# Indices of the expert rows in two halves, and two steps of the search alternating on VectorE in the prompt's mixers

## The chip, the cores and the metric

The kernel runs on one core of a Trainium2 chip. The time is that of one execution on the device, in microseconds (us); lower is better. The core has five engines with a queue each: TensorE (PE, matmuls, with PEld for its weight loads), VectorE (DVE), ScalarE (ACT), GpSimd (POOL) and SyncE (SP). They work through their queues in program order and wait for each other by semaphores. Sixteen DMA engines move data between HBM and the core's memory (SBUF); SP, ACT and POOL issue their transfers. The kernel before takes 2613.84 us, the median of 3 runs (2611.87 to 2614.37).

## The reference, cut to what matters

The kernel computes one inference step of a two-layer trunk, for 128 prompt tokens and for 256 sample tokens, with the same weights. A layer is a mixer (normalisation, one projection into four groups of heads, their mixing, an output projection) followed by a layer of single-neuron experts ("peer"). The change concerns the experts:

```python
def peer(x, w_q, sub_keys, u_tab, v_tab):
    q = (xt @ w_q).reshape(t, PEER_HEADS, 2, PEER_QDIM // 2)          # 8 heads, two halves
    s = jnp.einsum('thpc,hpkc->thpk', q, sub_keys)                    # 128 keys a half
    s_top, i_top = lax.top_k(s, PEER_TOPK)                            # 16 of 128, twice a head
    cand = s_top[:, :, 0, :, None] + s_top[:, :, 1, None, :]          # 16 x 16 sums
    cand_idx = i_top[:, :, 0, :, None] * PEER_NKEYS + i_top[:, :, 1, None, :]
    best, pos = lax.top_k(cand, PEER_TOPK)                            # the best 16
    idx = jnp.take_along_axis(cand_idx, pos, axis=-1)                 # 128 experts a token
    gate = jax.nn.softmax(best, axis=-1)
    act = gelu(einsum('ted,td->te', u_tab[idx], x))                   # a row of 1024 an expert
    return einsum('te,ted->td', gate * act, v_tab[idx])
```

Each token reads 128 rows of 1024 floats from each of two tables of 16384 rows.

## The kernel before, in words

Tokens lie on the 128 partitions, in tiles of 128: tile 0 is the prompt, tiles 1 and 2 are the samples. Four units of mixer work run one after the other: u = 0 (prompt, layer 0), 1 (samples, layer 0), 2 (prompt, layer 1), 3 (samples, layer 1). Each tile of a unit then has expert work under a number q, 0 for the prompt in layer 0, 1 and 2 for the samples, 3 for the prompt in layer 1, 4 and 5 for the samples.

**Gathers.** For each q there are a u phase and a v phase of 128 slots. `item_rows` (L548 and on) runs them on POOL's queue in one fixed order: for each slot one indirect DMA (L561) that fetches a row for each of the 128 tokens, half a megabyte, into the `ring` of RING = 12 such rows. It waits for `idx_ready` of this q before a u phase (L551), for `idxT_copied` before a v phase, and for each slot until the row 12 places earlier has been used. In a u phase DVE uses a row by one multiply-and-sum (L2039) whose result goes to `dots`; in a v phase TensorE uses it by matmuls into `pv` (L584, a helper that records all matmuls). Within a unit the order of phases is u of each tile, then v of each tile.

**Weaving.** The order of each engine's queue is written out by hand. The expert work of unit u - 1 is a list of side items, and the mixer of unit u has numbered points (`gap`) at which a given count of side items is put into every engine's queue. So the mixer of unit 1 carries the gathers of q = 0, that of unit 2 those of q = 1 and 2, that of unit 3 those of q = 3. The expert work of q = 4 and 5 runs alone at the end. In unit 0 the side items are the modulation vectors (w_mod), whose weight blocks use the ring's memory too; POOL's first wait is for the last use of these blocks. Four side steps of v rows in each sample unit stand behind the search, in the `topk0` and `topk1` gaps, the last four rows behind the transpose of tile 0's finished indices; in unit 2 twelve steps (48 rows) stand before that transpose.

**The search.** At the end of its mixer each unit has the stages `query` and `topk`. TensorE computes the queries and, for four quarters k of two heads each, the scores; ACT copies them to SBUF (`s_copied`); DVE does the rest. For each quarter `st_query` (L1926) first makes the lists: `top16` over 4 rows of 128 scores (8 rows in the sample units), that is five passes (maximum, index, replace, maximum, index: L1915, L1919, L1924), each over all rows and with a wait between passes. Then `quarter` (L1941) makes the second part: 72 candidate sums a head (L1950), `top16` over these, six small steps from positions to cells (L1960 to L1969), and for each of the two index halves marks, products and sums (L1979, L1983, L1987), each in two halves z of eight places; L1991 writes the 32 finished indices of the quarter to `idxrow`. `step()` counts an operation on a semaphore and `stepped()` gives the count to wait for. `st_topk` (L1995) converts the whole index row of a tile to integers (L2000), which is `idx_ready`; TensorE transposes it for the v gathers. DVE then loads the operand of the u phase to `pv` (L2030) and begins with its rows where the next unit's gaps put them.

SP alone loads the weight blocks (1 MB each), two buffers deep after unit 0.

## Time and profile before

| | us |
|---|---|
| median of 3 runs | 2613.84 |
| profiled execution, its own time | 2605.26 |
| its span | 2603.5 |
| POOL busy, 1540 instructions | 1454.3 |
| DVE busy | 1567.0 |
| TensorE matmuls busy | 1722.6 |
| 1536 gathers, 805.40 MB, share of the 16 DMA engines | 77.9% |

The profile's page gives busy times and shares of the span; "chain" is the work that ended last, followed back from the end, each step to what released it. In the slices the span is cut into 40 pieces of 65 us, and a digit is the busy share in tenths. In the time lines a row is a start, a duration, the engine, the line, the operation, what it writes and reads, how many were merged, and in brackets the idle time before it and what ended that. One operation's duration overlaps the next one's start where nothing is waited for.

### The profile page before, as it was taken

The numbers are of one execution on the slowest core, as the hardware profiler recorded it, in microseconds if no ns is written. First come the engines' busy times: TensorE is split into PE (matmuls) and PEld (weight loads), VectorE is DVE, ScalarE is ACT, GpSimd is POOL, SyncE is SP. The second block draws the span as 40 slices with busy tenths as digits, with TensorE's granted clock in tenths as the row PEclk, the third lists the DMA queues.
The fourth block names the chain that finished last, engine by engine and source line by source line (L and its number), as shares of the span: only waits on it lengthen the run. The fifth ranks groups of instructions, "written<-read, shape, count | busy, mean of one in ns | idle before, by whom it ended". The sixth has DMA issues, their size and how long they took to land.

```text
span 2603.5 us, 28008 instructions
## 1 busy us (share of the span) xinstructions
PE 1722.6 (66%) x10250; PEld 1054.1 (40%) x10250; DVE 1567.0 (60%) x4034; ACT 378.4 (15%) x949; POOL 1454.3 (56%) x1540
## 2 busy tenths in 40 slices
PE   7989698779963111099889798879971000088888
PEld 5858578745633011053244387756631000011111
DVE  2315999841998999921108289971599999900000
ACT  3222232031121000010111132222110000000000
POOL 0000455445656666767765646543657777777775
PEclk9989799779976555599999899969985555599999
DMA  9488699769989999999999989867989999999999
GB/s 398 174 337 338 251 421 335 260 226 353 404 356 421 420 420 420 420 354 417 401 421 420 379 353 378 279 233 277 413 328 411 420 420 420 420 419 420 413 420 369
DMA packets 249496, 959.36 MB, mean 368 GB/s; under 512 B 32400, under 2 KB 33680, under 8 KB 231568
## 3 DMA queue, kind: packets, MB, share of 16 engines
q0 software_dynamic: 221184, 805.40, 77.9%
q1 hardware_dynamic: 19584, 142.62, 13.6%
q10 hardware_dynamic: 8592, 9.56, 1.0%
q8 instruction: 82, 1.34, 0.2%
q14 instruction: 54, 0.44, 0.0%
HBM read 955.11 MB, written 2.36 MB: 368 GB/s over the span
## 4 chain that ended last, share of the span: by engine, by line
POOL 27%; DVE 24%; PE 22%; DMA 14%; issue 11%; ACT 2%; ACTq 0%; SPq 0%; POOLq 0%; DVEq 0%
POOL sb_ring L561 27%; PE pb L584 16%; DVE sb_ring L2039 10%; DMA sb_ring<-in_peer_v,sb_idxT 6%; DMA sb_ring<-in_peer_u,sb_idxu 6%; PE pv L584 5%; DVE sb_i16u L1919 1%; DMA sb_ring<-in_w_mod_blocks 1%; DVE sb_xe L1915 1%; DVE sb_big L1610 1%; DMA sb_wring<-in_w_in_blocks 1%; PE pb L587 1%; ACT sb_big L1148 1%; DVE sb_big L1983 1%; DVE sb_big L1979 1%
## 5 line engine op out<-in xcount | busy, mean ns | idle before, releaser
L561 POOL DMA_INDIRECT sb_ring<-in_peer_u,sb_idxu x768 | 725.3, 944 | 692.8 <-DVE sb_idxT L2007 281.1
L561 POOL DMA_INDIRECT sb_ring<-in_peer_v,sb_idxT x768 | 728.7, 949 | 442.6 <-issue 209.7
L2039 DVE CUSTOM_DVE_ANT_0 sb_ring<-sb_ring,pv 128x1024 f32<-128x1024 f32 x768 | 909.6, 1218 | 29.0 <-DMA sb_ring<-in_peer_u,sb_idxu 22.3
L584 PE MATMUL pv<-sb_ring,sb_wcol 128*32 128x512 f32 x3072 | 643.2, 623 | 77.3 <-DMA sb_ring<-in_peer_v,sb_idxT 69.9
L584 PE MATMUL pb<-sb_hT,sb_wring 128*128 128x256 f32 (+1 forms) x1920 | 372.9, 353 | 39.9 <-ACT sb_big L1148 26.4
L584 PEld LDWEIGHTS pb<-sb_hT,sb_wring 128*128 128x128 f32 x1920 | 319.4, 202 | 112.9 <-issue 75.1
L584 PEld LDWEIGHTS pv<-sb_ring,sb_wcol 128*32 128x32 f32 x3072 | 124.5, 111 | 538.3 <-DMA sb_ring<-in_peer_v,sb_idxT 360.9
L587 PE MATMUL pb<-sb_cst,sb_dots 128*128 128x128 f32 x6 | 2.5, 419 | 407.9 <-DVE sb_dots L2045 407.9
L584 PE MATMUL pb<-sb_big 128*128 128x128 f32 (+1 forms) x1696 | 200.6, 279 | 18.0 <-DVE sb_big L1728 14.6
L584 PEld LDWEIGHTS pb<-sb_big 128*128 128x128 f32 (+1 forms) x1696 | 190.5, 191 | 32.8 <-DVE sb_big L1728 18.8
L2076 DVE TENSOR_TENSOR sb_big<-pv,sb_big 128x512 f32<-128x512 f32 x4 | 2.7, 687 | 317.8 <-PE pv L584 317.8
L587 PEld LDWEIGHTS pb<-sb_cst,sb_dots 128*128 128x128 f32 x6 | 1.0, 161 | 410.5 <-DVE sb_dots L2045 410.5
L1148 ACT ACTIVATE sb_big<-pb 128x256 f32<-128x256 f32 (+3 forms) x192 | 72.9, 393 | 484.3 <-PE pb L584 465.1
L584 PE MATMUL pb<-sb_big,sb_cst 128*128 128x256 f32 (+5 forms) x232 | 55.3, 421 | 96.3 <-ACT sb_cinP L1148 45.0
L1908 DVE SCALAR_TENSOR_TENSOR sb_xT<-pb,sb_modT,sb_xT 128x128 f32<-128x128 f32 (+1 forms) x32 | 13.3, 417 | 148.8 <-PE pb L584 148.8
L584 PE MATMUL pb<-sb_wring,sb_hT 128*128 128x256 f32 x352 | 83.0, 395 | 28.8 <-DVE sb_cv L1606 26.6
L1915 DVE MAX8 sb_xe<-sb_dec 128x8 f32<-128x128 f32 x128 | 27.9, 280 | 97.6 <-ACT sb_cv L1148 58.5
L584 PEld LDWEIGHTS pb<-sb_wring,sb_hT 128*128 128x128 f32 x352 | 69.1, 199 | 40.8 <-issue 27.5
L584 PEld LDWEIGHTS pb<-sb_big,sb_cst 128*128 128x128 f32 (+2 forms) x232 | 40.2, 229 | 107.4 <-ACT sb_big L1148 61.4
L1728 DVE COPY_PREDICATED sb_big<-sb_lvl,pb 128x256 f32<-128x256 uint8 x60 | 29.6, 493 | 68.6 <-PE pb L584 68.6
L1148 ACT ACT_TABLE_LOAD x54 | 69.3, 1283 | 6.6 <-DVE sb_epsc L1563 4.1
L2039 DVE DVE_READ_ACCUMULATOR2_ANT sb_dots<- 128x1 f32 x768 | 63.3, 82 | 0.0
(240 smaller groups left out, 1665.3 us busy)
## 6 DMA issues: line engine op xcount, KB each, us to landing
sb_ring<-in_w_mod_blocks SPq DMA_DIRECT2D x38, 1024.0 KB, 9.0
sb_wring<-in_w_in_blocks SPq DMA_DIRECT2D x34, 1024.0 KB, 7.8
sb_wring<-in_w_q_blocks SPq DMA_DIRECT2D x26, 1024.0 KB, 8.3
sb_wring<-in_w_out_blocks SPq DMA_DIRECT2D x14, 1024.0 KB, 7.9
sb_ring<-in_peer_u,sb_idxu POOLq DMA_INDIRECT x768, 10.0
sb_ring<-in_peer_v,sb_idxT POOLq DMA_INDIRECT x768, 7.8
sb_wring<-in_w_mod_blocks SPq DMA_DIRECT2D x10, 1024.0 KB, 7.1
sb_ring<-in_w_in_blocks SPq DMA_DIRECT2D x6, 1024.0 KB, 18.3
```

The lines of the kernel that those rows point to most:

```text
L561: pool.indirect_dma_start(ring[:, j, :], None, a["tab_" + kind][l_of(q)], bass.IndirectOffsetOnAxis(ap=of, axis=0)).then_inc(rows_in[j], 16)
L584: return nc.tensor.matmul(out, lhsT, rhs, start=start, stop=stop)
L587: return nc.tensor.transpose(out, in_, ident[0:in_.shape[0], 0:in_.shape[0]])
L1148: return nc.scalar.activation(out, in_, f, **kw)
L1610: last = stt(y, cin[:, k % 2, n:n + NC], convT[:, k, n:n + 1], y, ALU.mult, ALU.add)
L1728: dve.copy_predicated(bit_columns(x, lv, d), bit_columns(bc1(lvl[:, 1 - d, lv, :], 4), lv, d), bit_columns(heads_of(pb[:, 2 + d, :]), lv, ...
L1908: stt(x, pb[:, 4 + j % 2, 0:NC], modT[:, l, 16 + j, g:g + 1], x, ALU.mult, ALU.add) \
L1915: last = dve.max(vals(r)[:, lo:lo + 8], rows(r))
L1919: last = dve.max_index(idx(r)[:, lo:lo + 8], vals(r)[:, lo:lo + 8], rows(r))
L1979: last = tt(eq[:, :, z, 0:m], bc2(at[:, :, z], m), bc1(bc1(mark[:, 0:m], 8), nh), pick)
L1983: last = tt(eq[:, :, z, 0:m], eq[:, :, z, 0:m], of[:, :, 0:m].unsqueeze(2).to_broadcast((P, nh, 8, m)), ALU.mult)
L2039: dve.tensor_tensor_reduce(out=row, in0=row, in1=pv[:, :, :].rearrange("p a b -> p (a b)"), scale=1.0, scalar=0.0, op0=ALU.mult, op1=ALU.a ...
```

## The change

The row of indices becomes ready in two halves: the first 64 slots (quarters 0 and 1) are converted on DVE right behind quarter 1, in all units, and POOL waits for them before slot 0 of a u phase and for the other half before slot 64. `top16` and `quarter` become generators that stop after each operation or small step; in the units with one tile (the prompt's, `nt == 1`) each stop of quarter k is followed by one operation of the lists of quarter k + 1, whose wait for the scores stands in front of its first operation. In all units the two halves z of marks, products and sums are counted each for itself, so that a half waits only for its own predecessor. No operation of the arithmetic is added or left out, but the conversion of each index row is two of 64 instead of one of 128.

```diff
+EARLY = SLOTS // 2
...
-                if kind == "u":
-                    pool.wait_ge(*done("idx_ready", q))
-                else:
+                if kind == "v":
                     pool.wait_ge(*done("idxT_copied", q))
                 for s in range(SLOTS):
+                    if kind == "u" and s in (0, EARLY):
+                        pool.wait_ge(*done("idx_ready", (q, s)))
...
             def top16(rows, n, vals, idx):
 
+                def counted(op, r):
+                    return op.then_inc(*step()) if r == n - 1 else op
+
                 for lo in (0, 8):
                     for r in range(n):
-                        last = dve.max(vals(r)[:, lo:lo + 8], rows(r))
-                    last.then_inc(*step())
-                    dve.wait_ge(*stepped())
+                        counted(dve.max(vals(r)[:, lo:lo + 8], rows(r)), r)
+                        found = stepped()
+                        yield
+                    dve.wait_ge(*found)
...
+            def st_query(u):
+                g, l, nt, NC, c0 = dims(u)
+                norm(u, 1)
+                for k in range(4):
+                    if k == 0 or nt == 2:
+                        for _ in lists(u, k):
+                            pass
+                    ahead = lists(u, k + 1) if nt == 1 and k < 3 else iter(())
+                    for _ in quarter(u, k):
+                        next(ahead, None)
+                    if k == 1:
                         dve.wait_ge(*stepped())
+                        for i, (q, t) in enumerate(seq_tiles(u)):
+                            dve.tensor_copy(idxu[:, t, 0:EARLY], idxrow[:, i, 0:EARLY]).then_inc(*tick("idx_ready", (q, 0)))
+                    for _ in ahead:
+                        pass
+
+            def lists(u, k):
...
+                gap(u, "query", 4 * k + 4)
+                for i in range(nt):
+                    dve.wait_ge(*done("s_copied", (u, i, k)))
+                yield from top16(lambda r: scr[r // 4][:, 4 * k + r % 4, :], 4 * nt, lambda r: v16[:, k, r, :], lambda r: i16u[:, r, :])
+                dve.tensor_copy(i16f[:, k, 0:4 * nt, :], i16u[:, 0:4 * nt, :]).then_inc(*step())
+                dve.wait_ge(*stepped())
...
+                    marked = []
                     for z, m in halves:
-                        last = tt(eq[:, :, z, 0:m], bc2(at[:, :, z], m), bc1(bc1(mark[:, 0:m], 8), nh), pick)
-                    last.then_inc(*step())
-                    dve.wait_ge(*stepped())
-                    for z, m in halves:
-                        last = tt(eq[:, :, z, 0:m], eq[:, :, z, 0:m], of[:, :, 0:m].unsqueeze(2).to_broadcast((P, nh, 8, m)), ALU.mult)
-                    last.then_inc(*step())
-                    dve.wait_ge(*stepped())
...
+                        tt(eq[:, :, z, 0:m], bc2(at[:, :, z], m), bc1(bc1(mark[:, 0:m], 8), nh), pick).then_inc(*step())
+                        marked.append(stepped())
+                        yield
+                    times = []
+                    for (z, m), made in zip(halves, marked):
+                        dve.wait_ge(*made)
+                        tt(eq[:, :, z, 0:m], eq[:, :, z, 0:m], of[:, :, 0:m].unsqueeze(2).to_broadcast((P, nh, 8, m)), ALU.mult) \
+                            .then_inc(*step())
+                        times.append(stepped())
+                        yield
...
-                dve.tensor_copy(idxu[:, t, :], idxrow[:, i, :]).then_inc(*tick("idx_ready", q))
+                dve.tensor_copy(idxu[:, t, EARLY:], idxrow[:, i, EARLY:]).then_inc(*tick("idx_ready", (q, EARLY)))
```

The small steps of `quarter` change in the same way: the wait for a step stands after the stop, in front of the next step.

## Rows read from the trace of the kernel before

**Rows 1.** The page: DMA in 40 slices, and the chain by engine.

```profile
DMA  9488699769989999999999989867989999999999
...
POOL 27%; DVE 24%; PE 22%; DMA 14%; issue 11%; ACT 2%; ACTq 0%; SPq 0%; POOLq 0%; DVEq 0%
```

**Rows 2.** POOL's time line (start us, us, ... [idle before]): first gathers; 764.68 the second's 13th.

```profile
281.56 1.08 POOL L561 DMA_INDIRECT sb_ring<-in_peer_u,sb_idxu  x1 [281.11 <-DVE sb_idxT L2007]
...
749.70 0.94 POOL L561 DMA_INDIRECT sb_ring<-in_peer_u,sb_idxu  x1 [12.49 <-DVE sb_gatew L2003]
...
764.68 0.94 POOL L561 DMA_INDIRECT sb_ring<-in_peer_u,sb_idxu  x1 [0.30 <-issue]
...
1946.41 0.94 POOL L561 DMA_INDIRECT sb_ring<-in_peer_u,sb_idxu  x1 [14.50 <-DVE sb_gatew L2003]
```

**Rows 3.** Windows: engines' busy us, TensorE's granted clock, DMA share, GB/s; others alike to 280.

```profile
260.00:270.00 10.00, 1.72 (x8) 1.16 (x7) 9.42 (x47) 1.76 (x2) 0.00 (x0) 0.71 0.00 0
```

**Rows 4.** DVE's time line in unit 0's search: first quarter, and its last row.

```profile
223.19 0.87 DVE L1915 MAX8 sb_xe<-sb_dec 128x8 f32<-128x128 f32 x4 [15.04 <-ACT sb_dec L1148]
...
228.77 0.51 DVE L1950 TENSOR_TENSOR sb_tok<-sb_xe 128x32 f32<-128x32 f32 x4
229.20 0.16 DVE L1953 COPY sb_tok<-sb_ke 128x2 f32<-128x2 f32 x1
229.27 0.18 DVE L1954 TENSOR_TENSOR sb_tok<-sb_ke 128x30 f32<-128x30 f32 x1
...
231.91 0.18 DVE L1960 TENSOR_SCALAR sb_pos<-sb_pos 128x32 uint32<-128x32 uint32 x1
232.13 0.42 DVE L1963 SCALAR_TENSOR_TENSOR sb_pos<-sb_pos 128x32 uint32<-128x32 uint32 x2
...
279.53 0.19 DVE L1991 SCALAR_TENSOR_TENSOR sb_tok<-sb_tok 128x32 f32<-128x32 f32 x1
```

**Rows 5.** ACT's time line: the copy of unit 0's scores of quarter 1.

```profile
232.39 0.60 ACT L1148 ACTIVATE sb_dec<-pb 128x512 f32<-128x512 f32 x1 [0.62 <-PE pb L584]
```

**Rows 6.** TensorE's time line: the last modulation matmuls from the ring.

```profile
254.62 1.93 PE L584 MATMUL pv<-sb_ring,sb_cinS 128*32 128x256 f32 x32
```

**Rows 7.** DVE's time line: first row operations of the three u phases, work behind the first's eighth.

```profile
287.47 1.22 DVE L2039 CUSTOM_DVE_ANT_0 sb_ring<-sb_ring,pv 128x1024 f32<-128x1024 f32 x1
...
299.43 0.19 DVE L1639 TENSOR_TENSOR sb_sca<-sb_raw,sb_lay 128x32 f32<-128x32 f32 x1
...
759.73 1.22 DVE L2039 CUSTOM_DVE_ANT_0 sb_ring<-sb_ring,pv 128x1024 f32<-128x1024 f32 x1
...
1958.42 1.22 DVE L2039 CUSTOM_DVE_ANT_0 sb_ring<-sb_ring,pv 128x1024 f32<-128x1024 f32 x1
...
1959.56 1.22 DVE L2039 CUSTOM_DVE_ANT_0 sb_ring<-sb_ring,pv 128x1024 f32<-128x1024 f32 x1
```

**Rows 8.** TensorE's time line in unit 1's projection: a wait for a weight block.

```profile
328.42 7.17 PE L584 MATMUL pb<-sb_hT,sb_wring 128*128 128x256 f32 x32 [1.52 <-DMA sb_wring<-in_w_in_blocks]
```

**Rows 9.** The chain in order of time (start us, us, what): that block's transfer.

```profile
320.03 8.35 DMA sb_wring<-in_w_in_blocks
```

**Rows 10.** DVE's time line in unit 1's last quarter: marks, then products.

```profile
742.61 1.02 DVE L1979 TENSOR_TENSOR sb_big<-sb_tok,sb_cst 128x256 f32<-128x256 f32 x2
743.67 1.03 DVE L1983 TENSOR_TENSOR sb_big<-sb_big,sb_tok 128x256 f32<-128x256 f32 x2
```

**Rows 11.** ACT's time line: unit 1's scores of quarter 2, second tile.

```profile
701.62 0.60 ACT L1148 ACTIVATE sb_cv<-pb 128x512 f32<-128x512 f32 x1 [0.29 <-PE pb L584]
```

**Rows 12.** TensorE's time line: last four v rows of units 1 and 3.

```profile
749.63 3.22 PE L584 MATMUL pv<-sb_ring,sb_wcol 128*32 128x512 f32 x16
...
1946.33 3.64 PE L584 MATMUL pv<-sb_ring,sb_wcol 128*32 128x512 f32 x16
```

**Rows 13.** DVE's waits from 755 to 1090 (for whom: us in total, times, longest).

```profile
DVE sb_ring L2039 <- DMA sb_ring<-in_peer_u,sb_idxu: 16.9, 14, 2.5
```

**Rows 14.** DVE's waits from 1090 to 1480, the same columns.

```profile
DVE sb_idxT L2007 <- PE pb L587: 46.0, 1, 46.0
```

More of the change, by code:

```diff
@@ L1930, in st_query @@
                 norm(u, 1)
+                for k in range(4):
[12 more added lines that the diff above has]
+            def lists(u, k):
+                nt = dims(u)[2]
                 scr = [dec[:, :, :, :].rearrange("p a b c -> p (a b c)").rearrange("p (a b) -> p a b", b=P),
                        cv[:, 0:8, :].rearrange("p a b -> p (a b)").rearrange("p (a b) -> p a b", b=P)]
-                for k in range(4):
-                    gap(u, "query", 4 * k + 4)
-                    for i in range(nt):
-                        dve.wait_ge(*done("s_copied", (u, i, k)))
-                    top16(lambda r: scr[r // 4][:, 4 * k + r % 4, :], 4 * nt, lambda r: v16[:, k, r, :], lambda r: i16u[:, r, :])
-                    dve.tensor_copy(i16f[:, k, 0:4 * nt, :], i16u[:, 0:4 * nt, :]).then_inc(*step())
-                    dve.wait_ge(*stepped())
-                    quarter(u, k)
+                gap(u, "query", 4 * k + 4)
[3 more added lines that the diff above has]
+                dve.tensor_copy(i16f[:, k, 0:4 * nt, :], i16u[:, 0:4 * nt, :]).then_inc(*step())
+                dve.wait_ge(*stepped())
             def quarter(u, k):
@@ L1949, in quarter @@
                     rows = a1 - a0
-                    last = tt(cand[:, 0:nh, at:at + rows * width].rearrange("p h (a b) -> p h a b", b=width),
-                              bc2(v[:, :, 0, a0:a1], width),
-                              v[:, :, 1, 0:width].unsqueeze(2).to_broadcast((P, nh, rows, width)), ALU.add)
+                    tt(cand[:, 0:nh, at:at + rows * width].rearrange("p h (a b) -> p h a b", b=width),
+                       bc2(v[:, :, 0, a0:a1], width),
+                       v[:, :, 1, 0:width].unsqueeze(2).to_broadcast((P, nh, rows, width)), ALU.add)
@@ L1953, in quarter @@
                 dve.tensor_copy(rise[:, 0:nh, 0:1], num[:, :, 0, 0:1])
-                last = tt(rise[:, 0:nh, 1:16], num[:, :, 0, 1:16], num[:, :, 0, 0:15], ALU.subtract)
-                last.then_inc(*step())
-                dve.wait_ge(*stepped())
-                top16(lambda r: cand[:, r, :], nh, lambda r: best[:, k, r, :], lambda r: pos[:, 1, 16 * r:16 * r + 16])
+                tt(rise[:, 0:nh, 1:16], num[:, :, 0, 1:16], num[:, :, 0, 0:15], ALU.subtract).then_inc(*step())
+                made = stepped()
```

47 lines of the change are left out of this document (32 added, 15 removed).

## The prediction

> **What bounds the kernel now.** I began with the chain of work that ended last and the 40 slices [rows 1]. The chain is spread over POOL, VectorE (DVE) and TensorE, and DMA is busy at nine tenths or more in most slices: no engine alone sets the end. So I asked, at each place where the gathers start anew, what they wait for: POOL's time line [rows 2]. It shows three pauses of consequence. The first gather of all starts at 281.56; at 749.70 and 1946.41 the first u gather of the next unit has waited 12.49 and 14.50 us for the search on DVE, though the v gathers before it were issued. Between 260 and 280 DMA moves nothing [rows 3]. So the stretches that the change touches are the four searches, one at the end of each unit's mixer; what follows each is paced by the 12 rows of the ring and by what empties it.
>
> **The first search (prompt, layer 0).** DVE runs it without a gap from 223.19 to 279.64 [rows 4]: four quarters of 14.1 us, 5.6 of lists (to 228.77) and 8.5 of second part. Of two operations that depend on each other the second starts about 0.04 after the first one's end (231.91 + 0.18, then 232.13); where none depends, it starts about 0.09 before that end (229.20 + 0.16, then 229.27). One dependence costs 0.13. A quarter has 24: six in the lists (five passes and the cast), eighteen in the second part (cells to maximum, five passes, six small steps, the last into the marks, six from the marks to the final sum). Paired with the next lists, 20 of the 24 find other work: the lists have 20 steps for the second part's 29, the cast keeps its own wait, and of the last six dependences four are covered by the halves having their own counts. 20 x 0.13 = 2.6; partners shorter than the gap cover it in part, so I take 2.3, for three pairs 6.9. The last quarter has no partner and gains its four halves, 0.5.
>
> The trace shows no operations of two passes alternating: the bounds are 0 and 2.6 a pair. A loss per step I exclude: the copy and the subtraction of 229.20 and 229.27 are unlike operations and still overlap. I take the upper part, as both spacings were measured in this search.
>
> Against this stand two things. The next quarter's lists begin with a wait for their scores, and the wait now stands behind the first step of the second part, in DVE's own queue, with the rest of the quarter behind it. ACT copies the scores of quarter 1 from 232.39, 0.60 long [rows 5]; DVE reaches the wait at about 229.5 and stands until 233.0: 3.5 us lost. TensorE's norm of the next unit and POOL wait behind that. Quarters 2 and 3 are copied well ahead. The conversion of half the indices after quarter 1, with its wait, is 0.35 (three dependent small steps at 0.11 to 0.13). Sum: 6.9 + 0.5 - 3.5 - 0.35 = **3.5 us earlier** at the end of the search.
>
> Here the Trainium skill speaks against the change: "VectorE: DVE Perf Modes", section "The DRAIN you can't avoid", says that the next operation waits for the pipe to empty anyhow and that semaphores between chained operations cost nothing. By it the pairs gain 0, the halves 0, and the search ends 3.9 later. Rows 4 disagree (0.07 from start to start against 0.22), so it stays a rival with a small chance.
>
> **The first gathers.** Two things must be there: the first 64 indices, by the same counting at 223.2 + 14.1 + 14.1 + 3.5 + 5.6 - 4.6 = 255.9, and 256.2 with the copy; and the ring, which the last modulation blocks of w_mod occupy until TensorE's matmuls of 254.62 end at 256.55 [rows 6]. So POOL starts near 256.8, not 281.56. It issues one gather each 1.245 us (749.70 to 764.68 is twelve) and has the 12 rows out by 272, in DMA's idle time. It then stops, since row 12 needs a row that DVE has used. What is gained is what DVE waited for: its first eight rows took from 287.47 to 299.43, and at 1.14 back to back (1958.42 to 1959.56) need 9.1 [rows 7]: 2.8 us go. DVE is then 6.3 ahead, but TensorE's projection, which follows the norm, only 3.5. Its weight blocks arrive late by 1.52 near 328 [rows 8], behind the burst of rows that now is over; that may shrink. Between 3.5 and 7.8, I take **5.0**, passed on whole, since POOL waits for consumers through this unit.
>
> **The sample units' searches (two tiles).** No alternation there, only the halves: a pair of halves takes 1.02 and the next starts after 1.06 [rows 10]; undependent it would start after 0.93. Two of three joints in each of two rounds are covered, 4 x 0.13 = 0.5 a quarter. Quarters 0 and 1 give it back (and hide the 0.35), since the next ones wait for scores: those of quarter 2 are copied only at 702.22 [rows 11]. Quarters 2 and 3 keep it: **1.0 in each unit**, bounds 0 and 1.2.
>
> **Second start (749.70).** The last v gather was issued 12.49 earlier, at 737.2; half the indices will be there since about 702.5, behind quarter 1. Rows 0 to 7 need v rows that TensorE uses by 743 or so, and go out from 737.2 to 747. Rows 8 to 11 need the last four v rows, whose matmuls stand in TensorE's queue behind the transpose of the finished indices, 749.63 [rows 12]. Row 12 needs DVE's first row, started 759.73 [rows 7] and used at 760.9, against 764.68 before. So the start that gains 12.5 on POOL gains 3.8 on the twelfth row. DVE waited 16.9 us for rows in this unit's u phase [rows 13], 1.2 of it in the first eight rows. The gain lies between 1.2 (no wait in the first rows, no lead kept) and 3.8 (the whole lead kept). I take **3.0**, nearer the upper end, as a lead keeps itself while DVE waits for rows and loses itself only when all 12 rows lie landed.
>
> **The prompt's search in layer 1.** Its scores come 15 us apart, so the new wait holds each second part back; it ends some 5 us later. TensorE asks for its indices only after 48 v rows: DVE waits 46.0 for TensorE there [rows 14]. That hides it; without this cover it would be 5. POOL meets no wait either, v gathers run on. 0.
>
> **Third start (1946.41).** As the second: POOL free at 1931.9, eight rows out by 1942, four after the matmuls of 1946.33 [rows 12], and row 12 after DVE's first row, started 1958.42 [rows 7], used 1959.6, against 1946.41 + 12 x 1.245 = 1961.35 before [rows 2]. **1.75**. From there to the end POOL issues without a gap and nothing takes this back. The two waits on POOL now stand at slots 0 and 64; behind slot 64 the indices are long complete.
>
> **Sum.** 5.0 + 1.0 + 3.0 + 0 + 1.0 + 1.75 = 11.75 us. The profiled execution took 2605.26 (span 2603.5), so 2593.5; the median of the runs is 8.6 above it, and 2613.84 less 11.75 gives **2602 us**, 0.45% faster. Own range from the bounds: gains of 3.5 + 0 + 1.2 + 0 + 1.75 = 6.5 to 7.8 + 1.2 + 3.8 + 1.2 + 1.75 = 15.8, so 2598 to 2607.
>
> **Rivals.** *The lead is given back at the ring.* For it: POOL gains 12 to 25 us at each start and stops after 12 rows; TensorE's weight blocks pace the projection. Then the first start with its search gives 0, the second 1.2, and the rest stays: 1 + 1.2 + 1 + 1.75 = 5, 2609. Against: DVE's waits for rows are on the chain.
> *No overlap on DVE* (the page's rule): first search 3.9 later, rows 2.8 earlier, so 1.1 lost; no halves; 3.0 + 1.75 stay: 3.7 gained, 2610.
> *Weight blocks behind gathers* (slower): rows are out earlier, and if blocks of the next projection land behind a fuller queue, TensorE waits on each. A block has 7.2 us of matmuls to land in and took 8.35 to land, with 1.52 of wait [rows 8, 9]. Two us more on the nine later blocks of the first sample unit are 18 against 12: 2620. It decides from 1.3 us a block. Against: the ring still caps the rows in flight at 12, and these land before the projection begins.
> *The change doesn't release POOL early*: the first half's count could be reached only with later work. All counts of this semaphore are DVE's, in program order; I give it nothing of its own.
>
> **How the numbers follow.** Forecast 0.69; lead given back 0.15; no overlap 0.05; slower 0.07; more than my bounds 0.04. A measurement can tell about 0.2%, 5.2 us, from no change. Faster: 0.69 + 0.04 + 0.02 of the first rival, which lies at the limit; same 0.13 + 0.05; slower 0.07. The range takes in the first two rivals at 2609 and 2610 and leaves out the slower one; with some 2 us for the spread of the runs (2611.87 to 2614.37) it goes at its lower end down to 2595, at its upper to 2611.
>
> **What would show it.** First u gather near 257, the 13th near 285; the first search ending near 276 with a gap of DVE from 229.5 to 233.0; eight first rows in 9.1 us; no pause of POOL before the first row of the second and third start, but one after the eighth; DVE's waits for rows in the second u phase down from 16.9 by 2 to 5. A search no shorter, or TensorE waiting longer on w_in blocks, would make the prediction wrong.

## The result, and the profile after

The changed kernel takes 2591.15 us, the median of 5 runs (2586.47 to 2599.57); the kernel before, run beside it, 2613.84 (2605.70 to 2614.37). The ratio is **0.9926** (95% interval 0.9903 to 0.9948), and in a second set of runs 0.9925 (0.990 to 0.995): faster by 19 to 20 us where 12 were forecast, and the median lies 4 us below the range that was given. The direction and the places were right. Two terms of the sum were less than half of what was measured: the second start (3.0 us forecast, 7.1 measured) and what the first gathers gain beyond the search (1.5 against 3.8).

The profiled execution shows a smaller difference: 2596.84 us, span 2595.0, against 2605.26 before. That is one execution of each, and executions of one kernel spread over 13 us here (2586.47 to 2599.57). The start of unit 0's search, which lies ahead of everything that the change touches, is at 229.57 in this one and at 223.19 before [rows 4], 6.4 us later. So the comparison below is made stretch by stretch, between marks that stand in both time lines.

The page of after (DMA in 40 slices; the chain by engine), for rows 1:

```profile
DMA  9478898768999999999999999867999999999999
...
PE 27%; POOL 25%; DVE 23%; DMA 12%; issue 10%; ACT 2%; ACTq 0%; SPq 0%; POOLq 0%; DVEq 0%
```

DVE's time line in the first search of after, for rows 4: its first row; the wait for the scores of quarter 1; the last index rows of quarters 0 and 1, and the conversion of half the indices.

```profile
229.57 0.87 DVE L1919 MAX8 sb_xe<-sb_dec 128x8 f32<-128x128 f32 x4 [12.54 <-ACT sb_dec L1149]
...
239.40 0.29 DVE L1919 MAX8 sb_xe<-sb_dec 128x8 f32<-128x128 f32 x1 [3.56 <-ACT sb_dec L1149]
...
250.15 0.19 DVE L2030 SCALAR_TENSOR_TENSOR sb_tok<-sb_tok 128x32 f32<-128x32 f32 x1
...
261.60 0.19 DVE L2030 SCALAR_TENSOR_TENSOR sb_tok<-sb_tok 128x32 f32<-128x32 f32 x1
261.83 0.20 DVE L1948 CAST sb_idxu<-sb_tok 128x64 uint32<-128x64 f32 x1
```

The wait behind the first step of the second part is 3.56; 3.5 was forecast. From one finished quarter to the next it is 261.60 - 250.15 = 11.45 us where it was 14.1.

POOL's time line of after at the three starts, for rows 2:

```profile
263.25 1.07 POOL L562 DMA_INDIRECT sb_ring<-in_peer_u,sb_idxu  x1 [262.80 <-PE pv L585]
...
290.88 0.94 POOL L562 DMA_INDIRECT sb_ring<-in_peer_u,sb_idxu  x1 [12.90 <-DVE sb_dots L2078]
...
737.91 0.94 POOL L562 DMA_INDIRECT sb_ring<-in_peer_u,sb_idxu  x1 [0.83 <-PE pv L585]
...
752.44 0.94 POOL L562 DMA_INDIRECT sb_ring<-in_peer_u,sb_idxu  x1 [4.42 <-PE pv L585]
...
761.18 0.94 POOL L562 DMA_INDIRECT sb_ring<-in_peer_u,sb_idxu  x1 [4.09 <-DVE sb_dots L2078]
...
1927.06 0.94 POOL L562 DMA_INDIRECT sb_ring<-in_peer_u,sb_idxu  x1 [0.31 <-issue]
...
1944.17 0.94 POOL L562 DMA_INDIRECT sb_ring<-in_peer_u,sb_idxu  x1 [7.35 <-PE pv L585]
...
1954.48 0.94 POOL L562 DMA_INDIRECT sb_ring<-in_peer_u,sb_idxu  x1 [5.65 <-DVE sb_dots L2078]
```

Read the brackets: the first gather starts when the modulation blocks leave the ring (6.4 later than the 256.8 of the forecast, as all of this execution), the second and third start with no pause to speak of, then POOL stands behind the eighth row for the last four v rows and behind the twelfth for DVE. That is the order of events that was forecast.

DVE's time line of after, for rows 7: the first rows of the first, second and third u phase, and the work behind the first's eighth row.

```profile
289.38 1.22 DVE L2078 CUSTOM_DVE_ANT_0 sb_ring<-sb_ring,pv 128x1024 f32<-128x1024 f32 x1
...
298.52 0.18 DVE L1640 TENSOR_TENSOR sb_sca<-sb_raw,sb_lay 128x32 f32<-128x32 f32 x1
...
759.68 1.22 DVE L2078 CUSTOM_DVE_ANT_0 sb_ring<-sb_ring,pv 128x1024 f32<-128x1024 f32 x1
...
1952.98 1.22 DVE L2078 CUSTOM_DVE_ANT_0 sb_ring<-sb_ring,pv 128x1024 f32<-128x1024 f32 x1
```

Eight rows take 298.52 - 289.38 = 9.14 (forecast 9.1). DVE's waits for rows in the second u phase, and its wait for the indices of unit 2, for rows 13 and 14 (us in total, times, longest):

```profile
DVE sb_ring L2078 <- DMA sb_ring<-in_peer_u,sb_idxu: 14.8, 11, 2.5
...
DVE sb_idxT L2046 <- PE pb L588: 41.9, 1, 41.9
```

The first fell by 2.1, which would speak for the 3.0 us of the forecast. It was the wrong thing to look at, as the next section shows.

### The profile page after: what moved, and what is told of

Its sections match the earlier page's. It is cut to its first block, busy times and chain, and to the rows that moved or that the text cites. A ratio compares the mean times of both kernels' runs of the same rounds, so it can differ in the third digit from the quotient of the medians.

```text
span 2595.0 us, 28026 instructions
## 1 busy us (share of the span) xinstructions
PE 1730.8 (67%) x10250; PEld 1063.7 (41%) x10250; DVE 1548.1 (60%) x4040; ACT 379.2 (15%) x949; POOL 1449.1 (56%) x1540
## 4 chain that ended last, share of the span: by engine, by line
PE 27%; POOL 25%; DVE 23%; DMA 12%; issue 10%; ACT 2%; ACTq 0%; SPq 0%; POOLq 0%; DVEq 0%
POOL sb_ring L562 25%; PE pb L585 19%; DVE sb_ring L2078 12%; PE pv L585 6%; DMA sb_ring<-in_peer_v,sb_idxT 5%; DMA sb_ring<-in_peer_u,sb_idxu 4%; DMA sb_wring<-in_w_in_blocks 1%; PE pb L588 1%; DVE sb_big L1611 1%; DMA sb_ring<-in_w_mod_blocks 1%; DVE sb_i16u L1924 1%; ACT sb_big L1149 1%; DVE sb_xe L1919 1%; DVE sb_big L1733 1%; DVE sb_big L1729 1%
## 6 DMA issues: line engine op xcount, KB each, us to landing
sb_ring<-in_w_in_blocks SPq DMA_DIRECT2D x6, 1024.0 KB, 15.3
```

## The experiments

Every kernel was timed against the kernel before on the same chip, and one execution of each was profiled. The table gives lengths between marks of DVE's time line (a start or an end of an operation), in us: the first search is from its first maximum to the end of its last index row; "TensorE idle in unit 1" is the stretch from the first row of the first u phase to unit 1's search less TensorE's matmul time in it; "end of search 1 to search 2" is from unit 1's last index row to unit 2's first maximum, the stretch in which the rows of the sample tiles are used in unit 2's mixer; "end of search 3 to end" answers to it for the last phases, up to the end of DVE's last operation (the span ends 2.5 us later in every kernel). For the changed kernel two executions stand.

| kernel | ratio (95%) | first search | TensorE idle in unit 1 | search 1 | end of search 1 to search 2 | end of search 3 to end |
|---|---|---|---|---|---|---|
| before | 1 | 56.53 | 51.3 | 95.86 | 616.59 | 655.12 |
| changed | 0.9925 (0.9900, 0.9950) | 52.13, 52.12 | 45.8, 48.1 | 94.85, 94.83 | 609.20, 609.29 | 652.76, 652.70 |
| early_only | 0.9946 (0.9924, 0.9968) | 56.77 | 44.4 | 96.05 | 609.85 | 651.93 |
| weave_only | 0.9960 (0.9943, 0.9978) | 51.70 | 49.1 | 94.84 | 616.64 | 655.81 |
| halves_only | 0.9987 (0.9969, 1.0005) | 54.53 | 50.0 | 94.85 | 617.51 | 655.35 |
| early_first | 0.9952 (0.9934, 0.9971) | 52.13 | 46.5 | 94.87 | 616.66 | 654.80 |
| early_two | 0.9948 (0.9928, 0.9969) | 51.90 | 45.9 | 94.84 | 614.51 | 653.06 |
| early_four | 0.9924 (0.9901, 0.9946) | 51.91 | 48.2 | 94.94 | 611.10 | 651.67 |
| load_u2 | 0.9984 (0.9968, 0.9999) | 52.11 | 46.7 | 94.93 | 623.06 | 652.71 |
| load_u1 | 0.9953 (0.9933, 0.9974) | 52.10 | 50.4 | 94.84 | 609.41 | 653.92 |
| v_ahead | 0.9910 (0.9888, 0.9931) | 52.11 | 47.6 | 94.98 | 608.70 | 652.10 |
| weave_late | 0.9917 (0.9895, 0.9940) | 49.99 | 46.0 | 94.83 | 611.05 | 652.76 |
| both | 0.9912 (0.9882, 0.9941) | 49.97 | 44.1 | 94.84 | 607.67 | 651.94 |

The intervals of the timed runs are 8 to 15 us wide. The lengths carry most verdicts, though only one execution of each kernel (two of the changed one) was profiled: in kernels that don't differ there, the searches repeat within 0.3 us, the stretch behind search 1 within 1.9 (609.20 to 611.05), the last within 2.0.

### The parts one by one

**early_only**: the kernel before with the index row in two halves.

```diff
-                if kind == "u":
-                    pool.wait_ge(*done("idx_ready", q))
-                else:
+                if kind == "v":
                     pool.wait_ge(*done("idxT_copied", q))
                 for s in range(SLOTS):
+                    if kind == "u" and s in (0, EARLY):
+                        pool.wait_ge(*done("idx_ready", (q, s)))
...
                     quarter(u, k)
+                    if k == 1:
+                        dve.wait_ge(*stepped())
+                        for i, (q, t) in enumerate(seq_tiles(u)):
+                            dve.tensor_copy(idxu[:, t, 0:EARLY], idxrow[:, i, 0:EARLY]).then_inc(*tick("idx_ready", (q, 0)))
...
-                dve.tensor_copy(idxu[:, t, :], idxrow[:, i, :]).then_inc(*tick("idx_ready", q))
+                dve.tensor_copy(idxu[:, t, EARLY:], idxrow[:, i, EARLY:]).then_inc(*tick("idx_ready", (q, EARLY)))
```

> The kernel before with the index row in two halves, and nothing else: no alternation, no counts of their own for the halves z. Theory (the terms of the sum add, as they stand in the prediction): the first rows' waits of 2.8 go less 0.35 for the extra conversion, 3.0 at the second start, 1.75 at the third: 7.2 us, a ratio of 0.9972. Rival 1 (the second start was mis-sized: the time line of the changed kernel shows unit 2's search 8.4 us earlier against the first row of the second u phase, and the last row 3.0 earlier against the third): 2.4 + 8.4 + 3.0 = 13.8 us, a ratio of 0.9947, and unit 2's search starts about 590 to 600 us after the second phase's first row, where before took 606.0. Rival 2 (the lead is given back at the ring): 0 + 1.2 + 1.75 = 3 us, 0.9989. In all three the first u gather starts when the modulation blocks leave the ring, some 25 us ahead of the end of the search.

0.9946, some 14 us, as rival 1 says: the stretch behind search 1 is 6.7 shorter, the last 3.2, and TensorE is idle 6.9 less in unit 1. The conversion costs 0.24 (56.77 against 56.53). The terms of the forecast's sum for these places were too small: their 7.2 us, a ratio of 0.9972, lie outside the interval (0.9924 to 0.9968).

**weave_only**: the changed kernel with `idx_ready` ticked once, behind the whole row, and awaited before slot 0.

> The changed kernel with the index row ready only as a whole: alternation in the prompts' mixers and counts for each half z, but POOL starts behind the finished row as before. Theory: the first search is 6.9 + 0.5 - 3.5 = 3.9 us shorter, each sample unit 1.0; unit 2's search is some 5 longer and hidden: 5.9 us in all, a ratio of 0.9977. Rival (the search's lead is lost again at the first gathers, which wait for rows then as before): 2.0 us, 0.9992. Rival (alternation is worth more than 2.3 a pair, as the changed kernel's quarters of 11.5 us show): search 56.4 to 51.6, then 4.8 + 2 = 6.8 us, 0.9974.

The first search is 4.83 shorter, as the second rival has it; the stretches behind searches 1 and 3 are those of before. The time, 0.9960, leaves room for 6 to 15 us: against the rival of 2.0, but no choice between the other two (5.9 and 6.8).

**halves_only**: weave_only with no partner.

```diff
-                    if k == 0 or nt == 2:
+                    if True:
...
-                    ahead = lists(u, k + 1) if nt == 1 and k < 3 else iter(())
+                    ahead = iter(())
```

> The kernel before with counts of their own for the two halves z of marks, products and sums, in all units; no alternation, whole index row. Theory: 0.5 a quarter: 2.0 in unit 0, 1.0 in units 1 and 3 each, unit 2 hidden: 4.0 us, a ratio of 0.9985; a quarter of unit 0 takes 13.6 us where it took 14.1. Rival (a wait on the predecessor's count costs nothing on DVE): 14.1 a quarter, ratio 1.000.

DVE's time line of this kernel, the last index rows of unit 0's quarters:

```profile
233.44 0.19 DVE L2025 SCALAR_TENSOR_TENSOR sb_tok<-sb_tok 128x32 f32<-128x32 f32 x1
247.05 0.19 DVE L2025 SCALAR_TENSOR_TENSOR sb_tok<-sb_tok 128x32 f32<-128x32 f32 x1
260.66 0.19 DVE L2025 SCALAR_TENSOR_TENSOR sb_tok<-sb_tok 128x32 f32<-128x32 f32 x1
274.26 0.19 DVE L2025 SCALAR_TENSOR_TENSOR sb_tok<-sb_tok 128x32 f32<-128x32 f32 x1
```

13.6 a quarter for 14.1, the search 2.00 shorter, searches 1 and 3 by 1.0 each: the theory, to a tenth. The timed runs alone (0.9987, 0.9969 to 1.0005) can't be told from no change. What costs is to wait for the count of the operation just before; a count of one's own, with another operation between, is worth 0.13 a joint. The rival that rested on the Trainium skill ("VectorE: DVE Perf Modes", section "The DRAIN you can't avoid": semaphores between chained operations cost nothing) falls with it. The same section adds "A next op that is not held starts earlier", which the prediction left out; the copy and the subtraction of [rows 4], which start 0.07 us apart, agree with that.

**after_again**: the changed kernel once more.

> The changed kernel as it is, once more, beside the kernel before on the same chip. Theory (the gain is the change's): a ratio of 0.990 to 0.995 again, and measured from the start of unit 0's search the end comes some 15 us earlier than before's. Rival (part of the gain came from the start-up before unit 0's search, which differs from one execution to another by some 6 us): the start of unit 0's search differs again between executions, the stretch from there to the end doesn't.

0.9925. From the start of unit 0's search to the end it is 18.4 us less than before, where the first profiled execution had 14.8. The rival's second half is refuted too: it isn't the start-up alone that differs. The stretch from the first row to unit 1's search took 363.85 and 358.53, that from unit 2's first row to unit 3's search 375.13 and 378.77. TensorE works for most of both. In the first its granted clock differs (0.89 and 0.92, windows below); in the second it doesn't (0.88 and 0.89), and where those 3.6 us come from is open. The other marks agree within 2.0 us.

### Where the gain at the second start comes from

**early_first**: the changed kernel, half indices only in the first of the six u phases.

```diff
-                    if kind == "u" and s in (0, EARLY):
-                        pool.wait_ge(*done("idx_ready", (q, s)))
+                    if kind == "u" and s in ((0, EARLY) if q in (0,) else (0,)):
+                        pool.wait_ge(*done("idx_ready", (q, s if q in (0,) else EARLY)))
```

> The changed kernel, but only the prompt's u phase of layer 0 (the first gathers) starts with half of the indices; all later u phases wait for the whole row as before. Theory (each start keeps its own gain): the stretch up to unit 1's search as in the changed kernel; from the second u phase's first row to unit 2's search 605.5 to 606 us, as in the three kernels without early indices (606.0, 605.6, 605.9), against 597.6, 598.4 and 598.9 in those with; from the third phase's first row to the end 642.6 against 639.6. So 10 to 11 us less gain than the changed kernel: a ratio near 0.9966. Rival (the 8 us in unit 2 come from work that runs ahead since the first start, not from the second): 598 there too, and a ratio near 0.994.

616.66, the length of before, and 654.80: each start keeps its own gain. (The time, 0.9952, with an interval of 0.9934 to 0.9971, can't choose between 0.9966 and the rival's 0.994.) So 7 us come from the second start alone, of which the thirteenth row explains at most 3.8.

DMA shows what else there is. DMA's busy tenths and GB/s in 40 slices of 1 us, from 25 us ahead of the second u phase's first row to 15 behind it, first of before, then of after:

```profile
DMA  9999999973100000579899879999999999999999
GB/s 410 430 410 422 414 410 430 397 324 123 66 4 0 0 0 0 74 266 258 254 406 344 214 301 423 410 403 410 393 410 414 426 422 418 430 406 430 414 418 430
```

```profile
DMA  9999999999999999997889999999999989999999
GB/s 406 451 381 426 418 418 426 389 434 414 422 426 401 442 406 430 418 401 315 205 303 404 430 417 426 401 418 430 352 360 311 324 320 348 352 324 389 397 397 414
```

Summed, the first 25 slices move 6.38 MB before and 10.01 after, the last 15 move 6.23 and 5.54: 3.63 - 0.69 = 2.94 MB more by the same point. And the long stretch behind it moves 408 to 411 GB/s at a DMA share of 1.01 (the windows below): there a byte that is already moved should shorten the stretch, by 2.94 / 0.411 = 7.2 us. But the last slices of after are still below those of before: the count stops in the middle of the loss. Windows from 25 us ahead of the end of search 1 to 40 behind it, of before and of after (columns as in the windows below; the last is GB/s):

```profile
724.17:789.17 65.00, 38.08 (x173) 19.87 (x171) 59.46 (x206) 13.13 (x27) 38.71 (x41) 0.79 0.90 356
```

```profile
723.08:788.08 65.00, 41.12 (x182) 22.42 (x179) 59.33 (x210) 14.09 (x29) 39.91 (x42) 0.76 1.00 390
```

That is 34 GB/s over 65 us, 2.2 MB. The three other kernels without early rows move 361 GB/s here, the four other executions with all of them 388 to 396: by these means the lead is 2.1 MB, 5.0 us at 0.411, and it stays the same up to 300 us behind the search. So the bytes account for 5 of the 7.1 us; some 2 us more appear later in the stretch, and no run shows why. Three experiments tell this theory of bytes from that of the ring.

**early_four** and **early_two**: only so many rows may go early.

```diff
-                    if kind == "u" and s in (0, EARLY):
-                        pool.wait_ge(*done("idx_ready", (q, s)))
+                    if kind == "u" and s in (0, 2):
+                        pool.wait_ge(*done("idx_ready", (q, EARLY if s else 0)))
```

(4 in the place of 2 in early_four.)

> The changed kernel, but POOL may issue only the first four rows of a u phase with half of the indices; the fifth waits for the whole row. Theory (what a start gains is set by the thirteenth row, which waits for DVE's first row, and by the stock of twelve rows behind it, not by how early the first ones go): eight rows behind the finished index take 8 x 1.245 = 10.0 us, DVE's first row ends 11 to 12 us behind it, so the thirteenth row stays 1.5 us behind DVE's first row, and the stretches stay at 598 (second phase's first row to unit 2's search) and 639.6 (third's to the end); ratio as the changed kernel, 0.9925. Rival (the gain is the DMA's idle time that is put to use, so it goes with the rows issued early, four of eight or twelve): half of it goes, 602 and 641, ratio near 0.995.

> The changed kernel, but POOL may issue only the first two rows of a u phase with half of the indices. Theory of bytes: four early rows gave 2.4 MB and 5.5 us from the end of unit 1's search to the start of unit 2's (616.6 without early rows, 611.1); two give 1.05 to 1.3 MB, 2.5 to 3.1 us: 613.5 to 614. Theory of the thirteenth row (a stock of twelve): ten rows behind the finished index take 12.4 us, the thirteenth then comes 2.4 us behind DVE's first row, where it came 4.95 behind without and 1.5 with the change: 2.5 of 3.45, so 5 to 5.5 us, 611.2 to 611.6. Ratio near 0.995 by the first, 0.994 by the second.

The stretch is 616.9 without early rows (mean of four kernels), 614.51 with two, 611.10 with four, 609.8 with the full number (mean of five executions, 609.20 to 611.05). Two rows are 1.05 MB, 2.6 us at 0.411, and 2.4 were measured; four are 5.1 and gave 5.8. The same windows around the end of search 1, of early_two and of early_four, bear this out: against the 360 GB/s of the four kernels without early rows they are 1.1 and 2.2 MB ahead.

```profile
717.99:782.99 65.00, 40.79 (x175) 21.92 (x173) 59.34 (x210) 13.43 (x27) 39.50 (x42) 0.74 0.94 377
```

```profile
724.01:789.01 65.00, 40.71 (x175) 21.80 (x173) 59.33 (x209) 13.37 (x27) 39.37 (x42) 0.74 0.99 393
```

So four early rows lead by as much as all of them do, and the two lengths differ by 1.3 us, less than the spread of 1.9. The thirteenth row doesn't decide this start, as two lines of early_two show, DVE's first row of the second u phase and POOL's thirteenth gather, and as the thirteenth gather of early_four shows:

```profile
754.58 1.22 DVE L2078 CUSTOM_DVE_ANT_0 sb_ring<-sb_ring,pv 128x1024 f32<-128x1024 f32 x1
```

```profile
756.08 0.94 POOL L562 DMA_INDIRECT sb_ring<-in_peer_u,sb_idxu  x1 [0.46 <-DVE sb_dots L2078]
```

```profile
762.10 0.94 POOL L562 DMA_INDIRECT sb_ring<-in_peer_u,sb_idxu  x1 [2.94 <-DVE sb_dots L2078]
```

In early_two it comes 1.50 behind DVE's first row (I had expected 2.4), just as in the changed kernel (761.18 behind 759.68). By that theory the whole gain should be there, and 4.7 us of it are missing. Counted from the end of search 1 the thirteenth gather stands at 13.1 in early_two (756.08 - 742.99), in early_four (762.10 - 749.01) and in the changed kernel (761.18 - 748.08), where before has 15.5 (764.68 - 749.17). So 2.4 us by the thirteenth row would explain early_two as well as the bytes do; it is the 5.8 of early_four and the 7.1 of all rows, with the thirteenth at the same place, that speak against it. My expectation for early_four (598, as the change) was nearer than its rival in the length (599.5 against 602), but for the wrong reason; two rows were needed to see it. In the last stretch it is otherwise: two rows already bring it from 655.3 (mean without) to 653.06, where all rows bring it to 652.8 (mean, 651.93 to 653.92). There the thirteenth row and the bytes say the same: in early_two as in the changed kernel the thirteenth gather comes 14.7 behind the end of search 3, and the windows from 25 us ahead of that end to 40 behind it move 335 GB/s in both. The two theories can't be told apart at this start.

**load_u2** and **load_u1**: six transfers of 1 MB more, which nobody reads, behind weight blocks of unit 2 or of unit 1.

```diff
+EXTRA = [2 * 24 + 22 * 2 + i for i in (1, 3, 5, 7, 9, 11)]
...
+                if b in EXTRA:
+                    sp.dma_start(spare[EXTRA.index(b)], a["w_mod_blocks"][0, EXTRA.index(b)]).then_inc(spare_in, 16)
+            sp.wait_ge(spare_in, 16 * len(EXTRA))
```

(`22 * 1` in the place of `22 * 2` in load_u1.)

> The changed kernel with six more transfers of 1 MB each (weight blocks copied within HBM, to a place that nobody reads), put by SP behind six of the weight blocks of unit 2's mixer. It measures what a byte costs in that stretch. Theory (what the second start gains is bytes: in the trace 3.6 to 3.9 MB more are moved in the 25 us ahead of the second phase's first row and 0.65 less in the 15 behind it, 3.0 MB, and the stretch that follows moves 411 GB/s with DMA busy throughout, so 3.0 / 0.411 = 7.3 us): 6.29 MB cost 6.29 / 0.411 = 15.3 us, from the end of unit 1's search to the start of unit 2's 609.3 + 15.3 = 624.6. Rival (the stretch is set by the ring and by who waits for the thirteenth row, and DMA has room): under 5 us, below 614.5.

> The same six transfers behind the same weight blocks of unit 1's mixer instead. Theory (there TensorE sets the pace and DMA moves only some 315 GB/s of 420, so bytes are nearly free, and so rows that go early gain little but the waits of the first ones): the stretch from the first u phase's first row to unit 1's search less TensorE's busy time in it stays within 44 to 49 us, as in the kernels with early indices, up to 3 us more where a weight block comes behind a transfer. Rival (bytes cost the same everywhere): 15 us more, some 61.

Windows (start:end, length, busy us of PE, PEld, DVE, ACT, POOL with counts; TensorE's granted clock, DMA share, GB/s) from the end of search 1 to search 2: before, after, early_two, load_u2.

```profile
749.17:1365.76 616.59, 296.77 (x1756) 166.78 (x1757) 370.96 (x697) 66.44 (x182) 424.87 (x451) 0.74 1.01 408
```

```profile
748.08:1357.28 609.20, 297.70 (x1756) 168.16 (x1757) 368.33 (x697) 66.39 (x182) 415.82 (x443) 0.74 1.01 410
```

```profile
742.99:1357.50 614.51, 301.35 (x1756) 169.33 (x1757) 368.88 (x697) 66.45 (x182) 421.86 (x449) 0.73 1.01 408
```

```profile
745.46:1368.52 623.06, 295.62 (x1756) 167.62 (x1757) 369.57 (x697) 66.38 (x182) 418.86 (x446) 0.74 1.01 410
```

The last two numbers of each line are the point: DMA is full in all four, and only the length moves. 6.29 MB cost 623.06 - 609.8 = 13.3 us, 2.1 us a MB (15.3 expected, under 5 by the rival); by the timed runs (0.9984 against 0.9925) it is 15. Some of these bytes found room: in the 65 us around the end of search 1 load_u2 moves 419 GB/s, where the changed kernel leaves DMA partly idle, 1.8 MB more than the mean of the five.

```profile
720.46:785.46 65.00, 38.62 (x179) 21.36 (x177) 61.17 (x214) 13.86 (x28) 40.19 (x42) 0.82 1.02 419
```

The other 4.5 MB then cost 3.0 us each.

The same bytes in unit 1, windows from the first u row to unit 1's search, of after and of load_u1:

```profile
289.38:653.23 363.85, 318.09 (x1911) 251.64 (x1911) 251.72 (x509) 88.32 (x215) 180.06 (x190) 0.89 0.84 315
```

```profile
284.94:653.55 368.61, 318.21 (x1911) 249.38 (x1911) 252.34 (x509) 88.15 (x215) 179.85 (x190) 0.89 0.86 326
```

TensorE works for the same time and is idle 50.4 us, 4 more than the 46.3 that ten executions with early indices show on average (44.1 to 48.2). So a byte costs there about a third of what it costs in unit 2, by one execution and with a spread as wide as the 4 us. By the timed runs (0.9953 against 0.9925) it would be 7 us, with intervals wider than that.

### Two edits that follow

**weave_late**: no partner in unit 2, and in unit 0 the next lists start at the 14th step of quarter 0's second part.

```diff
+LATE = 13
...
-                    if k == 0 or nt == 2:
+                    if k == 0 or u:
                         for _ in lists(u, k):
                             pass
-                    ahead = lists(u, k + 1) if nt == 1 and k < 3 else iter(())
-                    for _ in quarter(u, k):
-                        next(ahead, None)
+                    ahead = lists(u, k + 1) if u == 0 and k < 3 else iter(())
+                    for n, _ in enumerate(quarter(u, k)):
+                        if k or n >= LATE:
+                            next(ahead, None)
```

> The changed kernel with alternation in unit 0 alone, and there the next lists start only at the 14th step of quarter 0's second part, so that DVE doesn't stand for the scores of quarter 1; unit 2's search runs its quarters one after the other with the halves' own counts. Theory (the wait is lost time, 3.5 us): the first search goes from 52.1 us to 52.1 - 3.5 + 0.6 = 49.2, 0.6 for four of the lists' steps that lose their partner; the first row of the first u phase moves with it. Unit 2's search goes from 61 to 63 back to 57, as in the kernel with the halves alone, and nothing comes of it, since DVE waits for TensorE behind it. 2.9 us, ratio 0.9914. Rival (the wait was hidden, other work of DVE would wait instead): search 52, ratio 0.9925.

DVE's time line of this kernel; the wait that took 3.56 in the changed kernel takes 0.48:

```profile
232.21 0.29 DVE L1920 MAX8 sb_xe<-sb_dec 128x8 f32<-128x128 f32 x1 [0.48 <-ACT sb_dec L1150]
```

The first search takes 49.99, 2.1 less (2.9 expected), unit 2's 56.91 for 61.5 to 63.5. So the wait cost time, and the longer search of unit 2 cost none: from its start to unit 2's first row it is 110.6, and 110.4 and 112.2 with the change.

**v_ahead**: the last four v rows of the sample units stand ahead of the transpose.

```diff
-    "query": ([3] + [0, 1, 1, 1] * 2 + [1, 1, 1, 1] * 2, 1), "topk0": ([3], 0), "topk1": ([1], 0)}
+    "query": ([3] + [0, 1, 1, 1] * 2 + [1, 1, 1, 1] * 2, 1), "topk0": ([4], 0), "topk1": ([0], 0)}
```

> The changed kernel with the last four v rows of the sample units put ahead of the transpose of tile 0's finished indices in every queue (the fourth side step of the two gaps behind the search moves from the second gap to the first). Theory (in the changed kernel the ninth u row stands still for these matmuls, 4.42 and 7.35 us, and DVE waits 2.47 for the second tile's transpose behind them): POOL issues twelve u rows with no stop before the eighth's successor, DVE's first row comes 2.5 us sooner behind the end of the search (10.6 to 11.6 us before, 8.5 after), the thirteenth row follows it by 1.5 as now: 2.5 us at each of the two starts, 5 in all, ratio 0.9906. Rival (DVE's first row hangs on the copies of the sums and their transposes, which only move along): the first row comes at most 0.5 sooner, ratio as the changed kernel, 0.9925.

The stop behind the eighth row is gone, and DVE's first row comes 9.3 us behind search 1 (10.9 and 11.6 with the change) and 10.9 behind search 3 (13.2): 1.5 to 2.3 sooner at the one and 2.3 at the other, near what was expected. But of this the stretches to search 2 and to the end (608.70 and 652.10 against means of 609.8 and 652.8) keep 1.1 and 0.7, no more than their spread; where the rest goes was not followed further. The time, 0.9910, lies as expected and isn't to be told from the change's.

**both**: the two together.

> The changed kernel with both edits tried before: alternation in unit 0 alone and from the 14th step of quarter 0 on (the first search 2.1 us shorter), and the last four v rows of the sample units ahead of the transpose (the way from the end of unit 1's search to unit 2's start 0.5, from unit 3's to the end 0.7 shorter). Theory: they add, 3.3 us over the changed kernel, ratio 0.991. Rival (the lead of the first search is lost in unit 1, where TensorE sets the pace): 1.2 us, ratio 0.992.

Its first search is 2.15 shorter than the changed kernel's, the stretches behind searches 1 and 3 are 2.1 and 0.9 below the means: 5 us, of which only the first lies beyond the spread. The timed runs give 2584.72 and 0.9912 (0.9882 to 0.9941), which isn't to be told from 0.9925. It is the lowest median of all; that it beats the changed kernel is shown for the search's 2 us only.

## Why the prediction was right, and where it wasn't

| term | forecast | measured | from |
|---|---|---|---|
| first search | 3.5 | 4.4 | 56.53 to 52.1 |
| first gathers beyond it | 1.5 | 3.8 | TensorE idle in unit 1, 50.1 (three kernels) to 46.3 (ten executions) |
| search 1 | 1.0 | 1.0 | 95.86 to 94.84 |
| second start | 3.0 | 7.1 | 616.9 (four kernels) to 609.8 (five executions) |
| unit 2's search | 0 | 0 to 1.4 | its start to the next first row, 111.8 to 110.4 and 112.2 |
| search 3 | 1.0 | 1.0 | 96.19 to 95.17 |
| third start | 1.75 | 2.5 | 655.3 (four) to 652.8 (six) |
| sum | 11.75 | 19.8 (unit 2 at 0) | by the ratio 19 to 20 |

**The step that failed is the second start** (3.0 forecast, 7.1 measured), **and behind it the first gathers** (1.5 beyond the search, 3.8 measured). At the second start I had the events right: eight rows at once, a stop for the last four v rows, the thirteenth behind DVE's first row. I priced it by the thirteenth row, 1.2 to 3.8, and reasoned that a lead keeps itself or is lost. It can do more, because the stretch behind it isn't paced by the ring but by DMA. The slices of the page [rows 1] showed nines and I read them as one load among others; the window of the stretch says 408 GB/s, DMA share 1.01, for 617 us. The better price was the bytes moved in the 12.49 us in which POOL stood [rows 2], less all that is lost behind the twelfth row: 2.1 MB, 5.0 us. That bytes have a price there is shown by early_four (5.8 us with the thirteenth row where early_two has it) and load_u2 (13.3 us for 6.29 MB). The 2.94 MB and 7.2 us of the shorter count meet the 7.1 by where that count stops; the other 2 us stay open.

**First gathers.** Bounds 3.5 to 7.8 with the search, taken 5.0, measured 8.2. The 2.8 of the first eight rows went as forecast; of the remaining 1.0 the trace shows no single place (the wait for the block of rows 8 is 1.59 now for 1.52). I took a value between the bounds, since TensorE's projection would gain only the search's 3.5; measured, the stretch keeps about what DVE gains (4.4 and 2.8). Through which wait, no run shows. Here bytes cost less (load_u1), so I take it that the 4.45 MB that are moved early at this start (6.62 MB to 11.07 in the 40 us around the first row) bring no more; no run tests that.

**Search.** A pair gained 2.6, the upper bound, not 2.3: 56.53 - 51.70 = 4.83, with the 3.56 of the wait 8.4, less 0.5 for the last quarter 7.9, by three. That some partners are shorter than the gap took nothing off. The wait (3.5 against 3.56), the halves (0.5 a quarter) and the conversion (0.35 against 0.24) were right.

**Third start.** The events came as forecast: the thirteenth row follows DVE's first by 1.5 us where it came 3.1 behind, as POOL's line of before shows beside 1958.42 [rows 7].

```profile
1961.51 0.94 POOL L561 DMA_INDIRECT sb_ring<-in_peer_u,sb_idxu  x1 [0.30 <-issue]
```

But DVE's first row itself comes between 12.3 and 13.2 us behind the end of search 3 in the profiled executions of the kernels that don't move the v rows. From the end of search 3 (1945.87 before, 1939.81 after) the thirteenth row comes at 15.6 and 14.7, so it is 1.0 sooner and not 1.75. By the end the gain has grown to 2.5; where the other 1.5 comes from was not tested.

**Rivals.** The lead given back at the ring: in part. Of the 3.63 MB that the second start is ahead at DVE's first row, 2.2 are left in the windows up to 40 us behind the search, but the stretch keeps 7.1 us and not 1.2. No overlap on DVE: refuted by weave_only for the pairs and by halves_only for the halves. Weight blocks behind gathers: TensorE's waits for w_in blocks in unit 1 don't rise (3.3 us before, 2.5 after, three waits each).

**The level.** The forecast set out from 2613.84. Over three later sets, with 13 to 26 runs each, the kernel before has medians of 2608.75, 2609.88 and 2608.97, and single runs from 2596 to 2621; a difference forecast to a few us was tied to a level known to about five.

## What to carry to other kernels

Before pricing a lead, look at the DMA share and the GB/s of the stretch that follows: where DMA is full, count the bytes that are moved earlier, on to the point where both kernels move at the same rate again (here 40 us behind the search), and divide by the rate. That gave 5 of 7 us here. Where another engine sets the pace, count first the waits that go. An early start is worth the idle DMA time that it fills, and no more than the buffers can hold. On VectorE, put an independent operation between two that depend on each other and give each its own count; but look at what a wait that is woven in with the partner now holds up.

## What the runs showed of the hardware

Much of the spread between executions goes with TensorE's granted clock. Windows from the first u row to unit 1's search in two kernels that don't differ there, the changed kernel's second execution and early_first:

```profile
282.32:640.85 358.53, 310.48 (x1911) 246.12 (x1911) 252.02 (x509) 87.86 (x215) 179.50 (x190) 0.92 0.86 319
```

```profile
280.48:649.67 369.19, 322.66 (x1911) 255.50 (x1911) 251.94 (x508) 88.41 (x215) 179.80 (x190) 0.88 0.84 311
```

The same matmuls (x1911) take 310.5 us at a mean granted clock of 0.92 of the upper level and 322.7 at 0.88, and the stretch, which TensorE paces, is 10.7 us longer. The stretch ahead of unit 0's search goes the same way: 219.92 us at 0.95 (halves_only), 229.57 at 0.90 (the changed kernel's first execution). One profiled execution of each kernel can so hide or double a gain of 10 us; lengths of stretches that TensorE doesn't pace repeat within 1 to 2 us.

In the stretch that DMA fills a MB costs 2.1 us by load_u2 (3.0 without the bytes that found room) and 2.2 to 2.7 by the early rows (2.4 us for 1.05 MB, 5.8 for 2.10); 1 / 0.411 is 2.4.
